# Final RMSNorm computed per row tile inside the last FFN down-projection part

### What does this kernel compute?

```python
def layer(x, ...):
    ...                                   # mixer, memory cross-attention
    x = x + ffn(rmsnorm(x, norm_ffn))
def ffn(h):
    return (silu(h @ w_gate) * (h @ w_up)) @ w_down    # 2048 -> 5632 -> 2048
def rmsnorm(x, w):
    return x * rsqrt(mean(x * x, axis=-1) + 1e-5) * w
y_prompt = rmsnorm(xp, norm_final)
y_sample = rmsnorm(xs, norm_final)
```

### Which lines change?

The last of the five parts is handled apart. All eight of its down-projection weight blocks get places of their own, on the room of the gate and up weight buffers, and the loop over row tiles goes outside the loop over column blocks. Behind the eight column blocks of a row tile its final norm is recorded, which scales the residual in place and stores it from there. The weight vector of the norm lies on the room of the two down-projection buffers. The scheduler's default assumed latencies change too: 900 instead of 500 ns between engines, 250 instead of 150 ns on the same engine; the program is scheduled with these defaults. The other edits only count table switches when the program is built.

```diff
-    def schedule(self, window=600, lat_x=500.0, lat_s=150.0):
+    def schedule(self, window=600, lat_x=900.0, lat_s=250.0):
...
+        A_wgu0 = A.top
         wg_r = Rot([A.alloc([128, NK, 256], BF16) for _ in range(2)])
         wu_r = Rot([A.alloc([128, NK, 256], BF16) for _ in range(2)])
         aT = A.alloc([128, 10, TALL], BF16)
+        A_wd0 = A.top
         wd_r = Rot([A.alloc([128, 10, 256], BF16) for _ in range(2)])
...
+        def final_norm(i):
+            rows = trows(i)
+            ss = ss_r.next(); std = std_r.next(); rstd = rstd_r.next()
+            S.act(xn1[0:rows], resid[0:rows, i, :], AF.Square, accum_out=ss[0:rows])
+            S.act(std[0:rows], ss[0:rows], AF.Sqrt, scale=1.0 / D, bias=eps_t[0:rows])
+            S.recip(rstd[0:rows], std[0:rows])
+            S.stt('dve', resid[0:rows, i, :], resid[0:rows, i, :], rstd[0:rows], nfb[0:rows], ALU.mult, ALU.mult)
+            S.dma('sp', y[i * 128:(i + 1) * 128, :] if i < 8 else ys[:, :], resid[0:rows, i, :])
...
+            if not last:
+                for cbk in range(8):
...
+            else:
+                wdall = [A.alloc_at(A_wgu0 + cbk * 4096, [128, 8, 256], BF16) for cbk in range(8)]
+                nfb = A.alloc_at(A_wd0, [128, D], F32)
+                S.dma('sp', nfb, nfin.partition_broadcast(128))
+                for cbk in range(8):
+                    for fq in range(0, nf, 4):
+                        S.dma('pool', wdall[cbk][:, fq:fq + 4, :], wd3[:, f0 + fq:f0 + fq + 4, cbk * 256:(cbk + 1) * 256])
                 for i in range(9):
                     rows = trows(i)
-                    pb = bank(psr.next())
-                    for fl in range(nf):
-                        S.mm(pb[0:rows, 0:256], aT[:, fl, i * 128:i * 128 + rows], wdb[:, fl, :], start=(fl == 0), stop=(fl == nf - 1))
-                    rs = resid[0:rows, i, cbk * 256:(cbk + 1) * 256]
-                    S.tt('dve', rs, rs, pb[0:rows, 0:256], ALU.add)
+                    for cbk in range(8):
+                        pb = bank(psr.next())
+                        for fl in range(nf):
+                            S.mm(pb[0:rows, 0:256], aT[:, fl, i * 128:i * 128 + rows], wdall[cbk][:, fl, :], start=(fl == 0), stop=(fl == nf - 1))
+                        rs = resid[0:rows, i, cbk * 256:(cbk + 1) * 256]
+                        S.tt('dve', rs, rs, pb[0:rows, 0:256], ALU.add)
+                    final_norm(i)
             f0 += nf
-        r1_reset()
-        nfb = A.alloc([128, D], F32)
-        S.dma('sp', nfb, nfin.partition_broadcast(128))
-        yt_r = Rot([A.alloc([128, D], F32) for _ in range(2)])
...
-            yt = yt_r.next()
-            S.stt('dve', yt[0:rows], resid[0:rows, i, :], rstd[0:rows], nfb[0:rows], ALU.mult, ALU.mult)
-            S.dma('sp', y[i * 128:(i + 1) * 128, :] if i < 8 else ys[:, :], yt[0:rows])
```

More of the change, by code:

```diff
@@ L45 @@
 class _Op:
-    __slots__ = ('eng', 'fn', 'is_dma', 'pos', 'deps', 'signal', 'seq', 'dsem', 'dval', 'waits', 'is_pe_w', 'odeps', 'cost', 'idx', 'nbytes')
+    __slots__ = ('eng', 'fn', 'is_dma', 'pos', 'deps', 'signal', 'seq', 'dsem', 'dval', 'waits', 'is_pe_w', 'odeps', 'cost', 'idx', 'nbytes', 'tag')
 class Sched:
@@ L72, in op @@
         o = _Op(); o.eng = eng; o.fn = fn; o.is_dma = dma; o.signal = False; o.seq = 0
-        o.dsem = None; o.dval = 0; o.waits = None
+        o.dsem = None; o.dval = 0; o.waits = None; o.tag = None
         idx = len(self.ops)
@@ L266, in emit @@
                 ins.then_inc(self.sem[o.eng], 1)
-        self.stats = dict(n_ops=len(ops), n_waits=nw, sig={e: seqc[e] for e in self.ENGS}, cnt=dict(self.cnt))
+        _sw = 0; _last = None
+        for o in ops:
+            if o.eng == 'act' and o.tag and any(k in o.tag for k in ('Exp', 'Ln', 'Silu', 'Sqrt')):
+                grp = 'E' if ('Exp' in o.tag or 'Ln' in o.tag) else o.tag
+                if grp != _last: _sw += 1; _last = grp
+        self.act_switches = _sw
+        self.stats = dict(n_ops=len(ops), n_waits=nw, sig={e: seqc[e] for e in self.ENGS}, cnt=dict(self.cnt), act_switches=_sw)
         return self.stats
@@ L297, in act @@
         outs = [out] + ([accum_out] if accum_out is not None else [])
-        return self.op('act', lambda: nc.scalar.activation(out=out, in_=in_, func=func, scale=scale, **kw), outs, ins)
+        o = self.op('act', lambda: nc.scalar.activation(out=out, in_=in_, func=func, scale=scale, **kw), outs, ins)
+        if o is not None: o.tag = str(func)
+        return o
     def tt(self, eng, out, in0, in1, op):
@@ L1233, in build_nc @@
         f0 = 0
-        for nf in (10, 10, 8, 8, 8):
+        parts = (10, 10, 8, 8, 8)
+        wgu_flat = wg_r.items[0]
+        def final_norm(i):
[6 more added lines that the diff above has]
+            S.dma('sp', y[i * 128:(i + 1) * 128, :] if i < 8 else ys[:, :], resid[0:rows, i, :])
+        for pi, nf in enumerate(parts):
+            last = (pi == len(parts) - 1)
             for blk in range(nf // 2):
@@ L1249, in build_nc @@
                         S.tt('dve', aT[:, fl, g0:g0 + gsz], sg[:, 0:gsz], pbu[:, 0:gsz], ALU.mult)
[L1250 to L1254, removed]
+            if not last:
+                for cbk in range(8):
+                    wdb = wd_r.next()
+                    for fq in range(0, nf, 5):
+                        fe = min(nf, fq + 5)
+                        S.dma('pool', wdb[:, fq:fe, :], wd3[:, f0 + fq:f0 + fe, cbk * 256:(cbk + 1) * 256])
+                    for i in range(9):
+                        rows = trows(i)
+                        pb = bank(psr.next())
+                        for fl in range(nf):
+                            S.mm(pb[0:rows, 0:256], aT[:, fl, i * 128:i * 128 + rows], wdb[:, fl, :], start=(fl == 0), stop=(fl == nf - 1))
+                        rs = resid[0:rows, i, cbk * 256:(cbk + 1) * 256]
[7 more added lines that the diff above has]
+                        S.dma('pool', wdall[cbk][:, fq:fq + 4, :], wd3[:, f0 + fq:f0 + fq + 4, cbk * 256:(cbk + 1) * 256])
```

### What did one profiled run look like?

The page is one execution under the profiler, slowest core; times in us unless marked ns, Lnnn a source line. Parts: engine busy times, 40 slices in busy tenths (PEclk is TensorE's granted clock), DMA queues, the critical chain, the costliest instruction groups (busy, mean ns, idle before and its releaser), DMA issues.

```text
span 2431.9 us, 36039 instructions; the slowest of 8 cores (2403.7 to 2431.9 us)
## 1 busy us (share of the span) xinstructions
PE 1929.2 (79%) x12950; PEld 1098.9 (45%) x12950; DVE 881.6 (36%) x1570; ACT 599.3 (25%) x1115; POOL 483.1 (20%) x524
## 2 busy tenths in 40 slices
PE   1397999985655514995757599999999999999993
PEld 1344544432222201443333344864585475476473
DVE  2477653157876234222145211321131132132135
ACT  4742323135755301005423410001000100000003
POOL 1011011236664200001022011212211121121010
PEclk9998999985656656997757699999999999999997
DMA  8554354501002965667078056635674664554425
GB/s 193 172 70 54 46 73 46 60 1 23 14 1 30 127 184 153 131 125 117 10 102 109 11 70 70 79 45 74 74 91 53 70 77 61 73 70 52 70 36 165
DMA packets 267095, 187.26 MB, mean 77 GB/s; under 512 B 30305, under 2 KB 256993, under 8 KB 263338
## 3 DMA queue, kind: packets, MB, share of 16 engines
q0 software_dynamic: 215296, 121.79, 40.7%
q1 hardware_dynamic: 51626, 63.17, 8.6%
HBM read 285.27 MB, written 21.42 MB: 126 GB/s over the span
## 4 chain that ended last, share of the span: by engine, by line
PE 69%; DMA 9%; ACT 8%; DVE 7%; issue 5%; SPq 1%; POOL 0%; DVEq 0%; ACTq 0%; POOLq 0%
PE ps L287 66%; ACT arena L298 7%; DVE arena L301 4%; DMA s_ssm<-arena 4%; PE ps L290 3%; DVE arena L330 2%; DMA arena<-xpv 1%; DMA arena<-w_down 1%; DVE arena L316 1%; DMA arena<-sssm 1%; SPq L284 1%; ACT L298 1%; DMA arena<-xo 1%; DMA arena<-cmk 1%; DMA arena<-cmv 1%
## 5 line engine op out<-in xcount | busy, mean ns | idle before, releaser
L287 PE MATMUL ps<-arena 128*128 128x512 bf16 (+9 forms) x11654 | 1810.2, 313 | 233.1 <-DVE arena L301 141.5
L287 PEld LDWEIGHTS ps<-arena 128*128 128x128 bf16 (+3 forms) x11654 | 989.3, 103 | 1013.7 <-issue 388.6
L298 ACT ACTIVATE arena<-ps 128x512 f32<-128x512 f32 (+12 forms) x589 | 290.3, 517 | 1343.1 <-PE ps L287 1250.7
L301 DVE TENSOR_TENSOR arena<-arena,ps 128x256 f32<-128x256 f32 (+4 forms) x608 | 298.4, 495 | 815.9 <-PE ps L287 809.8
L298 ACT ACTIVATE arena<-arena 128x128 f32<-128x128 f32 (+11 forms) x432 | 279.8, 687 | 440.3 <-PE ps L290 150.1
L290 PE MATMUL ps<-arena 128*128 128x128 bf16 (+2 forms) x1296 | 147.8, 278 | 232.5 <-ACT arena L298 163.7
L301 DVE TENSOR_TENSOR arena<-arena 128x16 f32<-128x16 f32 (+9 forms) x426 | 238.5, 597 | 257.8 <-ACT arena L298 166.9
L290 PEld LDWEIGHTS ps<-arena 128*128 128x128 bf16 (+2 forms) x1296 | 113.9, 127 | 281.9 <-issue 273.8
L301 DVE TENSOR_TENSOR arena<-ps,arena 128x1024 bf16<-128x1024 bf16 (+4 forms) x135 | 117.0, 891 | 225.7 <-PE ps L290 130.1
L301 POOL TENSOR_TENSOR arena<-arena 128x512 bf16<-128x512 bf16 (+4 forms) x91 | 154.2, 1717 | 105.8 <-ACT arena L298 70.3
L284 POOL DMA_DIRECT2D arena<-w_gate x88 | 65.4, 758 | 551.3 <-PE ps L287 547.4
(11 more groups left out here) (16 smaller groups left out, 72.6 us busy)
## 6 DMA issues: line engine op xcount, KB each, us to landing
arena<-w_gate POOLq DMA_DIRECT2D x88, 256.0 KB, 7.3
arena<-w_up POOLq DMA_DIRECT2D x88, 256.0 KB, 10.4
arena<-w_down POOLq DMA_DIRECT2D x56, 320.0 KB, 5.8
arena<-w_in POOLq DMA_DIRECT2D x32, 512.0 KB, 13.9
arena<-xpv SPq DMA_DIRECT2D x8, 1024.0 KB, 8.4
arena<-xo SPq DMA_DIRECT2D x8, 1024.0 KB, 4.8
arena<-sssm SPq DMA_DIRECT2D x32, 256.0 KB, 3.9
arena<-w_out POOLq DMA_DIRECT2D x16, 512.0 KB, 11.4
```

The source lines that it names most:

```text
L287: return self.op('pe', lambda: nc.tensor.matmul(out, lhsT=lhsT, rhs=rhs, start=start, stop=stop, **kw), [out], [lhsT, rhs])
L298: return self.op('act', lambda: nc.scalar.activation(out=out, in_=in_, func=func, scale=scale, **kw), outs, ins)
L301: return self.op(eng, lambda: E.tensor_tensor(out=out, in0=in0, in1=in1, op=op), [out], [in0, in1])
```

### What were the times without the change?

| | before |
|---|---|
| time, median (lowest to highest) | 2428.95 us (2428.55 to 2429.35) |
| the profiled execution's own time | 2433.26 us |
| its span (slowest core; all cores) | 2431.9 us (2403.7 to 2431.9) |
| granted TensorE clock, by core | 0.870 to 0.877 |
| busy: TensorE, VectorE, ScalarE, GpSimd | 1929.2, 881.6, 599.3, 483.1 us |
| share of the chain that ended last: PE, DMA, ACT, DVE | 69%, 9%, 8%, 7% |

### Did it help?

The edit saved 0.56% of the run time.

| | before | after |
|---|---|---|
| median of the runs counted | 2428.4 us | 2414.6 us |
| ratio, with its 95% interval | | 0.9944 (0.9933 to 0.9954) |
| the profiled execution's own time | 2433.26 us | 2413.62 us |
| its span (slowest core; all cores) | 2431.9 us (2403.7 to 2431.9) | 2411.6 us (2393.1 to 2411.6) |
| from the last matmul to the end, all cores | 37.1 to 37.3 us | 14.6 to 14.7 us |

The ratio makes the changed kernel 13.6 us faster (2428.4 x 0.0056), 11 to 16 by the interval. Some executions ran on a lower clock on one die; the ratios and medians here leave them out.

A forecast was written before the change was run, and what follows sets the result against it. TensorE was taken to set the pace in the FFN, with a tail behind it that it does not bound. The sum was 2429 - 27 (tail) + 3 (late weights) - 5 (new order) = 2400 us, range 2368 to 2428.

The forecast's parts named there:

- the tail: Behind the last FFN matmul: of some 37 us only the last tile's chain, some 10 us, stays, taking 27 us off.
- late weights: Last down-projection part: half of the eight resident weight blocks load only after the last gate/up block; 3 us charged.
- the new order: All stages, above all scan and attention: raised scheduler latencies reorder the work; a gain of 5 us, 20 either way.
- Hidden norms: Last down-projection part: TensorE needs about 7 us a tile, VectorE 5.7, ScalarE 2.5, so eight of nine norms hide under matmuls.
- The feared way to a slower kernel: Latency-bound middle: the new order lengthens it by more than the tail gives back, say 40 us, for 2445 us; slower chance 0.05.

### Why was the prediction wrong in size?

The forecast was 2400 us, 29 us faster; 2414.6 us was measured, 13.6 us faster, inside the range of 2368 to 2428 but less than half the gain. The sum was -27 (the tail) + 3 (late weights) - 5 (the new order). By what was measured it is -22.5 + 0 + 8, or -14.5, near the 13.6. The range held because it allowed 20 us either way for the new order, not because that term was right.

- **The step that failed: "I lean to a gain of 5 us" for the scheduler's new latencies.** They cost 8 us, 2 to 13 by the interval. With the latencies alone raised in the kernel before, the time went to 1.0033 of it (1.0010 to 1.0055); with the fusion at the old latencies it was 0.9904, 23 us faster. This is the main cause of the small gain: the new order puts three loads of FFN gate weights on GpSimd's queue ahead of the last two loads of cached memory values. These land later by about the time that the three loads take: the last one 22.9 us after the last key load, where it was 17.5. TensorE waits for them, so the output projection of the memory attention starts 25.5 us after that key load, where it was 20.4. With the value loads put first and all else as changed, that stretch fell to 19.1 us and the kernel went to 0.9902 of the time before; with gate loads put ahead in the old order it grew from 20.4 to 24.5. The stretch shows about 5 of the 8 us this way, and its ranges over the cores lie apart. The times of the two kernels with the loads moved agree in direction, but their intervals overlap those of the same kernels without the move. Where the other 3 us are lost is not shown.
- **Tail, 27 us: right in kind, mis-sized.** The forecast let 10 of 37 us remain after the last matmul, for the chain of the last row tile. The time went from 37.1 to 14.6 us on every core, a gain of 22.5. The forecast left out two things: after the last store lands (issue at 2403.89, 4.2 us to landing) the core still runs to 2411.6, 3.5 us that were there before the change too; and the last adds wait 0.9 us because VectorE is scaling the tile before.
- **Late weights, 3 us charged** because half of the resident weights can load only behind the last gate and up block: next to nothing was lost. On the slowest core TensorE has no gap from 2165.62 to 2396.95 us, over the start of the last part; on the other cores the longest wait for these weights there is 0.25 us. Half of the loads were issued from 2304.33 us, during the last gate and up block, and half from 2333.77 us; the matmuls of the first half covered the second.
- **Hidden norms,** the forecast that eight of nine run under matmuls: right. TensorE has no gap, the scalings wait for nothing, and only the last tile's norm stands behind the last matmul.
- **The feared way to a slower kernel,** a new order that lengthens the middle, did happen, at 8 us and not at 40. About 5 of the 8 lie in one queue of loads and not in the order of the scan and attention that the forecast named.

### What carries over to other kernels?

A change that also touches the order of all the work is two changes; run each alone, because a local gain read well from the profile (22.5 us) can lose a third or more to a place that the diff does not name. Where one queue carries loads that are wanted now and loads for a later stage, and the DMA engines are full, look at the order of issue at the seam: a prefetch slipped ahead by a scheduler's model delays what is wanted by the time of its own bytes, here 5 us for three loads. Measure when the wanted load has landed, counted from a fixed point, and not its time from issue: that was 12 us in the kernel before and in the changed one. An order-only dependence at that seam took the delay away and added no semaphore wait.

### What did the runs show that was not expected?

The FFN's length varies between executions and cores, for the most part with the wait for the first weight load of each down-projection. In the profiled execution of the fused kernel with the old latencies, core 6 took 1030.1 us from the end of the last norm tile ahead of the FFN to its last matmul and core 0 took 1007.6 with the same instructions. TensorE's timeline on core 6 shows three of these waits:

```profile
1538.17 63.19 PE L293 MATMUL ps<-arena 128*128 128x256 bf16 x540 [3.38 <-DMA arena<-w_down]
...
1973.39 50.56 PE L293 MATMUL ps<-arena 128*128 128x256 bf16 x432 [4.68 <-DMA arena<-w_down]
...
2162.51 49.88 PE L293 MATMUL ps<-arena 128*128 128x256 bf16 x432 [4.42 <-DMA arena<-w_down]
```

With a fourth of 3.62 us and 0.8 us at the last part they come to 16.9 us on core 6, against 1.5 on core 0 (where the last two of the three are 0.27 and 0.75): 15 of the 22.5 us. The other 7 were not traced. That execution took 2410.83 us, the others counted of this kernel 2399.3 to 2402.2; so one execution can mislead by 10 us here, and a stretch read on all eight cores tells more.
